# Hosted projection slabs, sample rounds and load orders in a fused encoder layer: pieces, orders and places changed

## The edit

The diff does these things:
- it moves 8 hosted slabs: each first slot of a stream gives up one, and the fourth and the eighth slot of `RETAIN_SAMPLES` take four each;
- it makes each mix in four 128 x 512 instructions instead of one, and counts `mixed` in these;
- in stage A it loads and rounds the first weight piece in halves, and moves the rounding and storing of the sums from even tiles to the following odd ones;
- it loads q of stage C's first two tiles in stage A, ahead of the hosted weights, and gives the credits of two stages from POOL instead of SP;
- in stage R it puts both rotations of DVE behind `masked(t)`;
- it loads the first keys of stage S one slot earlier, puts `kT` elsewhere, and lets DVE's clearing of `qs` wait for the even stores instead of the odd ones.

```
-RETAIN_SAMPLES = [4, 12, 8, 4, 4, 4, 4, 8]
-STREAMS = [(5, 4)] * DEC_B
+RETAIN_SAMPLES = [4, 12, 8, 8, 4, 4, 4, 12]
+STREAMS = [(4, 4)] * DEC_B
...
-            eng.wait_ge(self.mixed, 4 * g + count - 1)
+            eng.wait_ge(self.mixed, SLABS * (4 * g + count - 1))
...
-        op(raw[b[out]], raw[b[one]], raw[b[other]], ALU.subtract).then_inc(self.mixed, 1)
+        for k in range(SLABS):
+            op(raw[b[out]][:, k], raw[b[one]][:, k], raw[b[other]][:, k], ALU.subtract).then_inc(self.mixed, 1)
...
+    def load_q(self, sp, t):
+        sp.wait_ge(*self.qT_stored(t, t % 2))
+        sp.dma_start(self.next_qT[:, t % 2].rearrange("p f n -> p (f n)"), row(self.c.qT, t)).then_inc(*self.q_in.inc(t % 2))
...
+        def load_half(half):
+            sp.dma_start(w[:, 0, half * 2 * WA:(half + 1) * 2 * WA].rearrange("p (k m) -> p k m", k=2),
+                         slabs(c.i["w_in"][0], CQA, CQA + WA)[:, 2 * half:2 * half + 2, :]).then_inc(w_in[6 * half], 16)
...
-        for n in range(3):
-            load_weights(n)
+        load_half(0)
+        load_half(1)
+        load_weights(1)
+        load_weights(2)
...
-            if t % 2 == 0 and t + 1 < PT:
+            if t % 2:
                 store_sums(t // 2)
...
                     H.load(sp, u)
+                A.sums_stored(sp)
+                A.load_q(sp, 0)
+                A.load_q(sp, 1)
                 sp.wait_ge(*proj_done(t, 1))
                 H.load_raw(sp, 0, "11")
...
+        def half_hi(half):
+            act.wait_ge(w_in[6 * half], 16)
+            cols = slice(half * 2 * WA, (half + 1) * 2 * WA)
+            nc.scalar.activation(c.exact(w_hi[:, 0, cols]), w[:, 0, cols], ACT.Copy).then_inc(w_hi_ready, 1)
+
         square(0)
-        weights_hi(0)
+        half_hi(0)
         hi(0)
+        half_hi(1)
...
-            if t % 2 == 0 and t + 1 < PT:
+            if t % 2:
                 sums_high(t // 2)
...
-            if t % 2 == 0 and t + 1 < PT:
+            if t % 2:
                 sums_low(t // 2)
...
-                if t == 0 and kk % 4 == 0:
-                    pe.wait_ge(w_lo_ready, piece + 1)
+                if t == 0 and piece == 0 and kk % 2 == 0:
+                    pe.wait_ge(w_lo_ready, kk // 2 + 1)
+                if t == 0 and piece and kk % 4 == 0:
+                    pe.wait_ge(w_lo_ready, piece + 2)
...
-        s.credit(sp)
-        c.retention.stage.credit(sp)
-
         def load_q(t):
-            sp.wait_ge(*s_done(t - 2))
-            if t < 2:
-                sp.wait_ge(*A.qT_stored(t, t % 2))
+            if t >= 2:
+                sp.wait_ge(*s_done(t - 2))
...
-        A.sums_stored(sp)
-        load_q(0)
-        load_q(1)
...
+        s.credit(pool)
+        c.retention.stage.credit(pool)
...
-            if n == 6:
+            if n == 5:
                 sp.wait_ge(even_stored, 16 * DEC_B // 2)
                 for b in range(2):
                     R.load_keys(sp, b)
...
-            rotate_q(t + 1)
             hosted(first)
             transposed(t)
-            rotate_k(t + 1)
             hosted(second)
             masked(t)
+            rotate_q(t + 1)
+            rotate_k(t + 1)
             hosted(third)
...
-    ck, kT, qs, pT, eo = room.take(2, 2, WA), room.take(2, FA, PAST), room.take(DEC_B, HA, DEC_S), room.take(2, 3, P), room.take(2, P)
+    ck, qs, pT, eo = room.take(2, 2, WA), room.take(DEC_B, HA, DEC_S), room.take(2, 3, P), room.take(2, P)
+    kT = [[c.at(WORK + off, FA // 2, PAST) for off in pair] for pair in ((2048, 2560), (3584, 4608))]
...
-        dve.wait_ge(c.odd_stored, 16 * DEC_B // 2)
+        dve.wait_ge(c.even_stored, 16 * DEC_B // 2)
```

More of the change, by code:

```diff
@@ L395, in split_hi @@
         else:
-            act.wait_ge(self.mixed, 4 * g + {"T1": 1, "T2": 2, "T4": 3, "T3": 4}[name])
+            act.wait_ge(self.mixed, SLABS * (4 * g + {"T1": 1, "T2": 2, "T4": 3, "T3": 4}[name]))
         self.finished(act, q - 2)
@@ L406, in split_lo @@
             eng.wait_ge(self.lo_ready, 4 * q + piece)
-        eng.wait_ge(self.mixed, 4 * g + {"11": 1, "21": 3, "T2": 3, "T3": 4, "T1": 2, "T4": 3, "22": 4}[name])
+        eng.wait_ge(self.mixed, SLABS * (4 * g + {"11": 1, "21": 3, "T2": 3, "T3": 4, "T1": 2, "T4": 3, "22": 4}[name]))
         (op or self.c.nc.vector.tensor_tensor)(self.raw_x[n][:, piece], self.raw[n][:, piece], self.high_f[q % 2][:, piece], ALU.subtract).then_inc(
@@ L615, in __init__ @@
         self.sum_hi_stored = [c.sem(f"a_sum_hi_stored{n}") for n in range(2)]
+        self.next = Stage(c.nc, "c")
+        self.q_in, self.aT_stored = self.next.dmas("q_in", "aT_stored")
+        self.next_qT = c.at(4 * 1024 + 6 * NKB * P + 2 * FA * P, 2, FA, P)
+    def load_q(self, sp, t):
+        sp.wait_ge(*self.qT_stored(t, t % 2))
+        sp.dma_start(self.next_qT[:, t % 2].rearrange("p f n -> p (f n)"), row(self.c.qT, t)).then_inc(*self.q_in.inc(t % 2))
     def sums_stored(self, sp):
@@ L641, in stage_a @@
     c.bias_ready = c.sem("bias_ready")
-    w_in = [c.sem(f"a_w{n}_in") for n in range(6)]
+    w_in = [c.sem(f"a_w{n}_in") for n in range(7)]
     sum_ready, sum_hi_ready, sum_lo_ready = (c.sem(f"a_sum_{n}") for n in ("ready", "hi_ready", "lo_ready"))
@@ L867, in weights_lo @@
         def weights_lo(n):
-            dve.wait_ge(w_hi_ready, n + 1)
+            dve.wait_ge(w_hi_ready, n + 2)
             nc.vector.tensor_tensor(c.exact(w[:, n]), w[:, n], c.high(w_hi[:, n]), ALU.subtract).then_inc(w_lo_ready, 1)
@@ L875, in sums_low, with half_lo @@
                 nc.vector.tensor_tensor(c.exact(sums[:, m]), sums[:, m], c.high(sums_hi[:, m % 2]), ALU.subtract).then_inc(sum_lo_ready, 1)
+        def half_lo(half):
+            dve.wait_ge(w_hi_ready, half + 1)
+            cols = slice(half * 2 * WA, (half + 1) * 2 * WA)
+            nc.vector.tensor_tensor(c.exact(w[:, 0, cols]), w[:, 0, cols], c.high(w_hi[:, 0, cols]), ALU.subtract).then_inc(w_lo_ready, 1)
         dve.wait_ge(ident_in, 48)
@@ L881, in _ @@
         normalized(0)
-        weights_lo(0)
+        half_lo(0)
         lo(0)
+        half_lo(1)
         for n in range(1, 6):
@@ L956, in stage_c @@
     past = [A.stage], [x for x in c.loose if x.name.startswith("a_")]
-    s = Stage(nc, "c")
+    s = A.next
     c.stages.append(s)
-    q_in, c.aT_stored = s.dmas("q_in", "aT_stored")
-    aT_stored = c.aT_stored
+    q_in, aT_stored = A.q_in, A.aT_stored
+    c.aT_stored = aT_stored
     s_done, s_out, max_ready, p_ready, inv_ready, n_ready, pT_done, pT_out = s.counters(
@@ L970, in stage_c @@
     qT = room.take(2, FA, P)
+    assert qT.offset == A.next_qT.offset
     nmax, rsum, rinv = room.take(HA), room.take(2, HA), room.take(HA)
@@ L1681, in keys @@
                 act.wait_ge(*s_done(n - 2))
-                nc.scalar.activation(kT[:, b, 2 * h:2 * h + 2].rearrange("p f n -> p (f n)"), ps[:, h, :], ACT.Copy).then_inc(*kT_out.inc)
+                nc.scalar.activation(kT[b][h].rearrange("p f n -> p (f n)"), ps[:, h, :], ACT.Copy).then_inc(*kT_out.inc)
         def weights(n):
@@ L1735, in scores @@
                 out = ps[32 * f:32 * f + 32, 2 + b, :]
-                nc.tensor.matmul(out[:, 0:PAST], q, kT[:, b, f, :], start=True, stop=True)
+                nc.tensor.matmul(out[:, 0:PAST], q, kT[b][f // 2][:, f % 2, :], start=True, stop=True)
                 ins = nc.tensor.matmul(out[:, PAST:NK], q, c.kS[:, f, n * DEC_S:(n + 1) * DEC_S], start=True, stop=True)
```

## What the kernel has to compute

```
h = rmsnorm(x); z = h @ w_in        # q_a k_a v_a | q_b k_b v_b | g_b | gate_a | gate_b
A = banded softmax attention over q_a, k_a, v_a       # prompt; samples attend to a cache of 256 keys
B = retention(rope(q_b), rope(k_b), v_b, state)       # decayed, with a running state per head
m = sigmoid(gate_a) * (A @ w_proj_a) + sigmoid(gate_b) * (swish(g_b) * norm(B) @ w_proj_b)
x = x + m @ w_out
x = x + hierarchical_moe(rmsnorm(x))                  # 32 experts, top 2 inside the top group
x = x + (p @ w_ple_proj) * sigmoid(rmsnorm(x) @ w_ple_gate);  y = rmsnorm(x)
```

## The kernel as it stood

| what | value |
|---|---|
| median of 3 runs | 1963.59 us (1958.65 to 1965.87) |
| the profiled execution's own time | 1961.13 us |
| its span, first to last instruction | 1959.3 us |
| PE busy | 1818.1 us, 93% of the span |
| DVE, ACT, POOL busy | 67%, 43%, 20% |
| granted TensorE clock, mean | 0.969 |

### Profiler output for the unedited kernel

The page is one execution under the profiler, slowest core; times in us unless marked ns, Lnnn a source line. Parts: engine busy times, 40 slices in busy tenths (PEclk is TensorE's granted clock), DMA queues, the critical chain, the costliest instruction groups (busy, mean ns, idle before and its releaser), DMA issues. The chain is left out here.

```text
span 1959.3 us, 26566 instructions
## 1 busy us (share of the span) xinstructions
PE 1818.1 (93%) x9302; PEld 1481.9 (76%) x9302; DVE 1311.3 (67%) x1662; ACT 838.7 (43%) x1051; POOL 399.3 (20%) x319
## 2 busy tenths in 40 slices
PE   5998899999899979698999998799999999999698
PEld 4787677777677867577888886688888888888586
DVE  4443756666577785556444534689898988898674
ACT  4221334433310100134222113487787778877442
POOL 1111554244243251000322001100000000000320
PEclk9999999999999999899999998799999999999799
DMA  7776678755857956696333436699999999998762
GB/s 247 251 264 248 229 281 301 259 167 180 280 192 253 338 211 225 232 355 246 145 143 133 172 118 286 224 382 397 398 398 400 401 394 397 404 400 325 282 202 76
DMA packets 142689, 530.91 MB, mean 271 GB/s; under 512 B 20608, under 2 KB 32008, under 8 KB 128008
## 3 DMA queue, kind: packets, MB, share of 16 engines
q1 hardware_dynamic: 132816, 503.66, 69.6%
q0 software_dynamic: 7200, 18.88, 2.8%
q10 hardware_dynamic: 2584, 7.21, 1.1%
HBM read 431.78 MB, written 105.25 MB: 274 GB/s over the span
## 5 line engine op out<-in xcount | busy, mean ns | idle before, releaser
L2840 DVE TENSOR_TENSOR expert_w_rounded<-arena,expert_w_rounded 128x2048 fp32r<-128x2048 f32 x126 | 283.1, 2289 | 36.6 <-ACT expert_w_rounded L2775 34.6
L161 PE MATMUL psum<-host_w_rounded,host_x_rounded 128*128 128x512 f32 x640 | 264.1, 413 | 38.3 <-DVE arena L450 12.7
L162 PE MATMUL psum<-host_w_rounded,host_x_rounded 128*128 128x512 f32 x640 | 253.4, 396 | 0.0
L163 PE MATMUL psum<-host_w_rounded,host_x_rounded 128*128 128x512 f32 x640 | 253.4, 396 | 0.0
L162 PE MATMUL psum<-expert_w_rounded,expert_x_rounded 128*128 128x512 f32 x640 | 250.2, 391 | 0.0
L2775 ACT ACTIVATE expert_w_rounded<-arena 128x2048 fp32r<-128x2048 f32 x126 | 233.9, 1911 | 0.5 <-ACT arena L2494 0.5
L161 PE MATMUL psum<-expert_w_rounded,expert_x_rounded 128*128 128x512 f32 x504 | 202.1, 401 | 0.0
L163 PE MATMUL psum<-expert_w_rounded,expert_x_rounded 128*128 128x512 f32 x504 | 197.0, 391 | 0.0
L398 ACT ACTIVATE host_w_rounded<-arena 128x512 fp32r<-128x512 f32 x140 | 78.5, 619 | 254.0 <-PE psum L163 249.0
L161 PEld LDWEIGHTS psum<-host_w_rounded,host_x_rounded 128*128 128x128 f32 x640 | 122.9, 192 | 71.8 <-issue 44.0
L163 PEld LDWEIGHTS psum<-host_w_rounded,host_x_rounded 128*128 128x128 f32 x640 | 122.5, 191 | 27.0
(11 more groups left out here) (310 smaller groups left out, 3780.0 us busy)
## 6 DMA issues: line engine op xcount, KB each, us to landing
arena<-w_gate_e SPq DMA_DIRECT2D x32, 2048.0 KB, 15.1
arena<-w_up_e SPq DMA_DIRECT2D x32, 2048.0 KB, 15.4
arena<-w_down_e SPq DMA_DIRECT2D x32, 2048.0 KB, 14.0
host_x_rounded<-hx_scratch SPq DMA_DIRECT2D x80, 512.0 KB, 5.2
host_x_rounded<-sx_scratch SPq DMA_DIRECT2D x80, 512.0 KB, 4.4
arena<-w_in SPq DMA_DIRECT2D x26, 1024.0 KB, 8.2
y_scratch<-arena SPq DMA_DIRECT2D x49, 512.0 KB, 12.3
z_scratch<-arena SPq DMA_DIRECT2D x90, 256.0 KB, 5.3
```

Source lines behind the costliest of these rows:

```text
L161: nc.tensor.matmul(out, x_hi, w_hi, start=first, stop=False)
L162: nc.tensor.matmul(out, x_hi, w_lo, start=False, stop=False)
L163: return nc.tensor.matmul(out, x_lo, w_hi, start=False, stop=last)
L2840: nc.vector.tensor_tensor(c.exact(raw), raw, c.high(his[0 if last_down(n, e) else n][:, half, :]), ALU.subtract).then_inc(*w_lo_ready[n].inc)
```

## Measured

Change in run time: -2.4%.

The changed kernel took 1914.75 us (median of 4 runs, 1912.62 to 1916.89), the kernel before 1962.11 us beside it (1958.65 to 1965.87). The ratio is 0.9758, its 95% interval 0.9736 to 0.9781: faster by 2.4%. The forecast was 1910 us with a range of 1896 to 1933.

The account below looks back on a forecast made before the run. PE is busy for most of the span, so only its idle or half-clock time, mostly waits ended by DVE, can pay. Terms sum to 53.1 us off 1961.1, giving 1908.0, or 1910 for the median; range 1896 to 1933.

Parts of the forecast that it names:

- Stage A, sums one tile later: Stage A: moving the sums to odd tiles removes PE's wait behind DVE's diagonal; 10.0 us, bounds 1 to 11.
- The halves of the first weight: Start of stage A: PE starts some 3 us sooner but tile 0 ends no sooner; 0, from 0 to 1.
- A to C: Start of stage C: q loaded in stage A and faster splits beside mix pieces give 7.0 us, from 0 to 9.
- Stage R: Stage R: rotations behind the mask and faster splits recover idle time and clock; 28.7 us, from 13 to 32.
- the rotations alone: Stage R: moving DVE's rotations, without any help from mix pieces, gives 13 us.
- my sign that the clock stays at 1.00: Stage R: PE's waits at L442 and L450 fall under 2 us each and its granted clock stays at 1.00.
- Slabs, R to S, and S: Rounds to stage S: more slab cover 1.4 us, earlier keys and queue draining 3.0, fuller streams 3.0.
- the credits' wait would stay: Start of stage S: SP's credits still follow the odd stores, so key transposes still wait some 5 us.
- the 6.6 us of other idle time: Stage S: idle time not for values, most of it to go because each slot ends with its eviction.
- The first rival: Mixes: POOL's next piece takes the port before waiting DVE, so pieces don't help; 1933 us, chance 0.12.
- The second: Stage A to C: the moved sums hold PE as before, at odd tiles or hosted weights; 1922 us, chance 0.09.
- The third: Stage R: POOL's rotation of the next tile becomes the bound and slows the kernel; 1973 us or more, chance 0.03.

Follow-up runs that it names:

- Experiment 5: Changed kernel with rounding and storing of the sums on even tiles again, in all three places: 1925.73 us, ratio 0.9824.
- experiment 6: Changed kernel with the two loads of q behind hosted weight piece 12 on SP's queue: 1914.09 us, ratio 0.9767.
- experiment 7: Changed kernel with three of four host activation loads, and q, behind hosted weight pieces 11 and 12 on SP's queue: 1915.02 us, ratio 0.9759.
- experiment 11: Changed kernel with SP reordered in stage A, POOL giving S's credits, earlier sample q and odd stores, values one stream sooner: 1909.04 us.
- experiment 12: Changed kernel with all earlier SP moves, plus last stage A stores, R's first host activations and third stream's keys moved ahead: 1902.07 us.
- experiment 3: Kernel before the change with only the mixes cut into four pieces: 1946.17 us, ratio 0.9918.
- experiment 1: Changed kernel with each mix as one instruction again: 1933.64 us, ratio 0.9867.
- experiment 2: Changed kernel with DVE's two rotations in stage R back in their old places: 1931.05 us, ratio 0.9848.
- Experiment 8: Changed kernel with the slabs of before, 8 going from the rounds of sample states back to the streams: 1923.34 us, ratio 0.9809.
- experiment 9: Changed kernel with stage S's credits given by POOL and q of the samples loaded right behind the first keys: 1911.47 us, ratio 0.9749.
- experiment 10: Changed kernel with the values of each stream of stage S loaded one stream sooner: 1910.91 us, ratio 0.974.
- experiment 4: Changed kernel with each mix in eight instructions of 128 x 256: 1920.43 us, ratio 0.9789.

## Review

### Why the prediction was right, and where it was off

The total lay inside the range, 4.75 us above the forecast. Between the medians the gain was 47.4 us of the 53.1 forecast, and between the profiled executions, of which the changed kernel's was its slowest of four, 44.3. Only stage A gave all that it was to give, and the start of stage C fell furthest short. Term by term, against the stages of the profiled executions:

- **Stage A, sums one tile later: 10.0 forecast, 11.4 found** (9.6 to 11.4 over the kernels with this stage A). Experiment 5 takes back all 11.4. The halves of the first weight, costed at 0, were not tried alone; the first tile's transposes start at 37.32 us instead of 37.59, so they are worth little.
- **A to C: 7.0 forecast, 2.0 found (1.6 to 3.0 over the kernels with this code). This is the step that failed.** The splits came out as I had them (1.77 us for a blocked one, where I took 1.9), and q no longer waits. But I took off only 0.8 us for the two loads of q and the last pair's stores, which now stand ahead of T1's weights on SP. T1 in fact starts 5.46 us after the end of A, 4.04 later than before (1.42). Experiment 5, with the last sums stored a tile sooner again, starts it 2.45 us sooner, and experiment 6, with q behind 12, 1.63: together 4.08, all of it. That would not have been the whole gain either, since I had costed T1 as if only DVE stood behind it: experiments 7, 11 and 12 start it 4 us sooner, and q, the last store of q and POOL's second mix come due right there. The pieces alone gave 3.1 (experiment 3), no less than the whole change there.
- **Stage R: 28.7 forecast, 26.6 found (23.0 to 26.6 over the kernels with this stage R).** Pieces, rotations and clock are shown by experiments 1 to 3. I had the rotations alone at 13, found 11.8. The four new waits on odd tiles are 0.96 to 1.01 us where I took 0.8. What I had put at nothing is the wait for host activations: SP issued them behind a wait for stage C's stores, and DVE's lateness had covered it. It took 2.2 to 3.9 us, and in the profiled executions of experiments 7 to 11 the clock was 0.50 to 0.71 in the 5 us behind it, so my sign that the clock stays at 1.00 held in the changed kernel but not in all of those. Experiment 12 takes the wait away.
- **Slabs, R to S, and S: 1.4 + 3.0 + 3.0 forecast, 3.1 found in all.** Cut where PE starts the first hosted unit of stage S (828.35 before, 791.31 after), and with 5.4 us for the slabs that moved, the rounds and the switch gave 2.5 of 4.4 and stage S 0.6 of 3.0. Experiment 8 gives the slabs 3.3, so the earlier keys and DVE's wait for the even stores gave nothing that shows. I had written that the credits' wait would stay, and it did (5.4); q too stayed behind the odd stores (4.9 where I expected some 4). In stage S the value waits grew by 3.5, for which I had allowed 3.6, but of the 6.6 us of other idle time there, which I had going to nearly nothing, 2.5 stayed. Experiments 9 and 10 show the waits for credits, q and values to be SP's order.

The first rival, that pieces don't help DVE, is refuted by experiments 1, 3 and 4. The second, that the sums move their wait along, came true in part, 3.1 us between A and C and nothing in stage A. The third, POOL's rotation as the bound, did not show: no wait of PE in stage R ends with POOL. The lower end of the range does not follow from its own terms (1961.1 - 66 + 2.5 is 1897.6, not 1896); nothing hangs on it here.

### What to carry to other kernels

When one engine's long instruction blocks another's short ones, cut it, but only until the blocked ones are off the path: quarters gave 18.9 us; eighths cut the wait further, from 1.77 to 1.22 us, and gave no time. A load that is moved ahead pushes back each transfer behind it on its queue, stores included, so list what the next stage waits for in order of need, loads and stores alike, before placing it. Removing the latest of several nearly equal waits gives only the distance to the next one.

### What was not expected of the hardware

The wait of the two engines goes both ways, which the forecast had only for DVE. POOL's pieces in the changed kernel, the three from 187.0 on, beside the blocked splits, and four a little later, alone:

```profile
L380 POOL TENSOR_TENSOR arena<-arena x3: 1669/1725/1738, 187.0 to 190.3; 128x512 f32<-128x512 f32 x3
...
L380 POOL TENSOR_TENSOR arena<-arena x4: 1285/1292/1303, 193.5 to 197.2; 128x512 f32<-128x512 f32 x4
```

From the start of one blocked split to the start of the next it is 1.69 us. Alone, DVE's instructions of this shape follow each other in 0.60 us and POOL's pieces in 1.24, together 1.84. So the two overlap by some 0.15 us: cutting a mix shortens how long DVE is held at a time, and saves hardly any of what a pair of instructions costs.

A store of 256 KB that stood behind 22 and 21 on the queue still held DVE at 191.65 us in experiment 11, 10 us after SP issued it at 181.67; in experiment 12, ahead of them, it was issued at 178.89 and held DVE until 187.41, 8.5 us later. And what follows stage S, with the same instructions in every kernel here, took 1044.0 to 1050.3 us: a scatter larger than several of the single edits.
